# The layer-0 mixer of tiles 0 and 1 as one new sequence, with the MLP begun on tile 0 alone

## What was changed

For layer 0, tiles 0 and 1, the places of all instructions come from new tables (`FIRST`, `LRU0`, `EXTRA`, in microseconds turned into units of place by `early`). The x projection is now first; it and the left half of the output projection run over four banks at once, channel chunk by channel chunk, as their inputs come. The left half of `w_out` is loaded into two places outside the ring (`OUT0`), one of them in the part of X of tile 2. The buffers of tile 1 (`XNT1`, `CAT1`, `XB1`) lie in the part of X of tiles 2 and 3, so these tiles of x are loaded after tile 1's output projection and transposed in stage 1, late. The spatial products stand apart from the u projection. The recurrence steps go channel group by channel group, and the square of the decay moves from ScalarE (a second Exp) to GpSimd (a product). The transposes of x, of the spatial weights and of the sample states are gathered into fewer, larger copies out of PSUM. The RMSNorm for the MLP is done for each tile by itself, and the first two MLP units run on tile 0 (8 groups of 8 matmuls) and then on tile 1 (`HEAD`); the other 14 units and the mixer of tiles 2 to 4 share the rest of stage 1. The diff, cut to its core:

```diff
-    (0, 0): [0.05, 0.65, 2.3, 2.618, 3.55, 5.4, 6.566, 8.352, 8.966],
-    (0, 1): [3.454, 5.15, 6.136, 7.356, 8.006, 8.606, 9.868, 11.6, 12.45],
-    (1, 0): [0.0, 0.515, 1.25, 1.65, 1.7, 4.7, 5.6, 5.75, 6.817],
-    (1, 1): [2.25, 5.95, 6.7, 7.4, 7.45, 8.75, 11.45, 12.864, 13.3],
+    (1, 0): [3.204, 3.604, 4.446, 4.831, 4.851, 7.189, 7.99, 8.137, 8.157],
+    (1, 1): [3.849, 7.944, 8.694, 9.436, 9.456, 10.836, 12.62, 13.158, 14.174],
...
+FIRST = {
+    (0, 0): ((0.05, 10.36), (0.35, 10.36), (0.45, 17.28), (0.75, 17.28), (1.08, 21.74)),
+    (0, 1): ((1.08, 24.82), (1.12, 26.45), (1.6, 26.49)),
...
+LRU0 = {
+    'conv': (39.88, 2.54, 73.95, 2.46),
...
+EXTRA = {
+    'spatial': (51.69, 0.0, 88.36, 0.26),
...
+HEAD = [16.021, 16.65, 18.133, 18.157, 18.6]
...
-XPL = [-9.1, 2.5, 5.0, 5.65]
+XPL = [None, None, 18.893, 18.484]
...
-        XNT1 = XNR[:, 0:4096].rearrange("p (c n) -> p c n", c=8)
-        CAT1 = XNR[:, 4096:8192].rearrange("p (c n) -> p c n", c=8)
+        T2 = [XNR[:, 1024 * i:1024 * (i + 1)].bitcast(F32) for i in range(8)]
+        XNT1, CAT1 = [[X[:, c0 + k // 4, 1024 + 256 * (k % 4):1280 + 256 * (k % 4)].bitcast(BF16) for k in range(8)]
+                      for c0 in (4, 6)]
+        LAST = [[XBR[:, 512 * i:512 * (i + 1)] for i in range(4)],
+                [XNTR[:, 2048:3072].bitcast(F32), XNTR[:, 3072:4096].bitcast(F32),
+                 CATR[:, 0:1024].bitcast(F32), CATR[:, 1024:2048].bitcast(F32)]]
+        XB1 = X[:, 0:4, 1533:2048]
+        OUT0 = [X[:, 0:4, 1024:1280].bitcast(BF16), TR[:, 3072:4096].bitcast(BF16).rearrange("p (k n) -> p k n", k=4)]
...
+        def first(l, t):
+
+            return l == 0 and t < 2
+
+        def early(us):
+
+            return 16 + (us - 104) / 12.0
+
+        def start_at(what, t, n):
+
+            a, b = EXTRA[what][2 * t:2 * t + 2]
+            return early(a + b * n)
...
+            if first(l, t):
+                knots = FIRST[(t, int(x))]
+                for (x0, y0), (x1, y1) in zip(knots, knots[1:]):
+                    if x <= x1 or x1 == knots[-1][0]:
+                        return early(y0 + (x - x0) * (y1 - y0) / (x1 - x0))
...
+        def unit_at(s, i, x):
+
+            if s == 1:
+                return HEAD[4] + (32 - HEAD[4]) * (i + x - 2) / 14
+            return 16 * s + i + x
+
         def mlp_groups(s):
 
             l, g = mlp_of(s)
-            for i in range(16):
+            if s == 1:
+                for n, (ti, i) in enumerate(itertools.product(range(2), range(2))):
+                    for mi in range(4):
+                        yield (HEAD[n] + (HEAD[n + 1] - HEAD[n]) * (0.01 + 0.24 * mi), l, g, 0, 0, i,
+                               i * 4 + mi, mi, (ti, *FT[g][ti]))
+            for i in range(2 if s == 1 else 0, 16):
...
-                    for h in range(2):
+                    for h in (1,) if first(l, t) else (0, 1):
...
         def lru_bufs(l, t, j):
 
-            B = T1 if l == 0 and t < 2 and j >= 2 else T
-            return B[j % 2], B[2 + j % 2], B[4 + j % 2], B[6 + j % 2], cat(l, t)[:, 4 + j, :]
+            if (l, t) == (0, 1) and j >= 2:
+                return *LAST[j - 2], cat(l, t, 4 + j)
+            B = (T1 if j < 2 else T2) if first(l, t) else T
+            return B[j % 2], B[2 + j % 2], B[4 + j % 2], B[6 + j % 2], cat(l, t, 4 + j)
...
+            def even_x(l, t):
+
+                if first(l, t):
+                    yield place(l, t, 4.08)
+                    W = unit_ready(pe, ("x", l, t))
+                    banks = [bank("x_", (l, t, j), aXb, (l, t, j)) for j in range(4)]
+                    for k in range(8):
+                        pe.wait_ge(vXn, ("mix", l, t, k))
+                        for j in range(4):
+                            mm = handle.matmul(banks[j][:, :], W[:, k, j * 128:(j + 1) * 128], xnt(l, t, k),
+                                               start=(k == 0), stop=(k == 7))
+                            if k == 7:
+                                mm.then_inc(*mX.up((l, t, j)))
+                    return
...
+                    pe.wait_ge(dOut, 1)
+                    banks = [bank("o", (l, t, m), vO, (l, t, m)) for m in range(4)]
+                    for k in range(8):
+                        pe.wait_ge(vCat, (l, t, k))
+                        for m in range(4):
+                            mm = handle.matmul(banks[m][:, :], OUT0[k // 4][:, k % 4, m * 128:(m + 1) * 128],
+                                               cat(l, t, k), start=(k == 0), stop=(k == 7))
+                            if k == 7:
+                                mm.then_inc(*mO.up((l, t, m)))
+                for h in (1,) if first(l, t) else (0, 1):
...
+                    order = [(step, j) for some in ((0, 1), (2, 3, 4)) for j in range(4) for step in some]
...
+            def first_norm(t):
+
+                for c in range(8):
+                    yield start_at("xf", t, c)
+                    dve.wait_ge(aRs, ("mlp", 0, t, 1))
+                    for j in (2, 3):
+                        dve.wait_ge(vScan, (0, 0, j, 1))
+                        dve.wait_ge(vCat, (0, 1, j))
+                    gain = FFN0 + c
+                    stt(XN[:, c, 512 * t:512 * (t + 1)], X[:, c, 512 * t:512 * (t + 1)], VECT[:, gain:gain + 1],
+                        RSF0[:, 512 * t:512 * (t + 1)], op0=ALU.mult, op1=ALU.mult).then_inc(*vXf.up((0, 0, c, t)))
...
-                        yield (-13, -11.5, -11, -10.9)[t] + 0.01 * h
-                        if t == 1:
-                            sp.wait_ge(dX[0][h], (0, h))
+                        yield early((1.0, 33.0, 120.0, 124.0)[t] + 0.05 * h)
+                        if t == 1 and h == 0:
+                            sp.wait_ge(dRing[slot_of[units[1][2]]], units[1][2])
                         elif t == 2 and h == 0:
-                            sp.wait_ge(dRing[1], units[1][2])
-                        elif t == 3 and h == 0:
-                            sp.wait_ge(dRing[2], units[2][2])
+                            sp.wait_ge(mO, (0, 1, 7))
+                        elif t == 3:
+                            sp.wait_ge(dX[2][h], (2, h))
...
+            def first_out():
+                yield early(57.0)
+                pool.wait_ge(dX[1][1], (1, 1))
+                pool.wait_ge(mTr, "xs")
+                src = I["w_out"][0].rearrange("(k p) n -> p k n", p=128)
+                for i in range(2):
+                    handle.dma_start(out=OUT0[i], in_=src[:, 4 * i:4 * i + 4, 0:512]).then_inc(*dOut.up(i))
...
+                    yield lru_place(l, t, lru_at(l, t, j, "square"))
+                    _, thr, _, a_, _ = lru_bufs(l, t, j)
+                    pool.wait_ge(aDecay, (l, t, j, 0))
+                    handle.tensor_tensor(thr, a_, a_, ALU.mult).then_inc(*kDecay.up((l, t, j)))
```

More of the change, by code:

```diff
@@ L56 @@
 }
+FIRST = {
+    (0, 0): ((0.05, 10.36), (0.35, 10.36), (0.45, 17.28), (0.75, 17.28), (1.08, 21.74)),
+    (0, 1): ((1.08, 24.82), (1.12, 26.45), (1.6, 26.49)),
+    (0, 2): ((2.08, 38.02), (2.38, 43.9)),
+    (0, 3): ((3.08, 48.56), (3.44, 51.33)),
+    (0, 4): ((4.05, 23.1), (4.2, 32.91)),
+    (0, 6): ((6.08, 58.32), (6.1, 69.8), (6.4, 71.63)),
+    (0, 7): ((7.08, 77.46), (7.88, 83.74)),
+    (1, 0): ((0.05, 50.48), (0.75, 56.88), (1.08, 56.88)),
+    (1, 1): ((1.08, 59.88), (1.12, 59.88), (1.6, 61.83)),
+    (1, 2): ((2.08, 70.55), (2.38, 77.04)),
+    (1, 3): ((3.08, 79.14), (3.44, 82.27)),
+    (1, 4): ((4.05, 63.38), (4.2, 71.55)),
+    (1, 6): ((6.08, 100.4), (6.1, 102.99), (6.4, 103.18)),
+    (1, 7): ((7.08, 107.57), (7.88, 119.45)),
+}
+LRU0 = {
+    'conv': (39.88, 2.54, 73.95, 2.46),
+    'copy': (41.99, 2.79, 76.03, 3.03),
+    'gate': (42.87, 2.92, 77.61, 3.86),
+    'tanh': (42.94, 3.34, 80.22, 3.06),
+    'gx': (47.11, 3.42, 87.23, 3.44),
+    'exp': (54.8, 3.1, 89.71, 2.19),
+    'square': (55.59, 2.16, 89.99, 2.31),
+    'ln': (56.99, 4.0, 91.38, 3.07),
+    'root': (58.84, 3.01, 91.91, 2.47),
+    'b': (59.04, 3.1, 92.37, 3.72),
+    'scan': (58.95, 3.24, 97.78, 2.59),
+    'carry': (61.47, 5.46, 98.93, 2.91),
+}
+EXTRA = {
+    'spatial': (51.69, 0.0, 88.36, 0.26),
+    'bias': (55.21, 0.65, 87.16, 0.07),
+    'product': (53.95, 0.08, 86.4, 1.34),
+    'ugelu': (48.12, 1.41, 81.32, 1.5),
+    'gmul': (72.26, 0.67, 104.25, 0.71),
+    'norm': (80.38, 34.33, 107.98, 33.98),
+    'xf': (101.72, 0.57, 128.62, 0.15),
+    'x': (0.66, 0.37, 45.44, 0.41),
+    'x2': (3.58, 0.87, 50.48, 0.11),
+    'wm': (35.12, 0.0, 41.85, 1.41),
+    'st': (36.39, 0.2, 27.8, 1.3),
+}
+ENDS = {
+    'v': 78.49,
+    'u': 83.0,
+    'x': 67.99,
+    'g': 102.02,
+}
+HEAD = [16.021, 16.65, 18.133, 18.157, 18.6]
 MLPN = {
-    0: [11.6, 12.1, 14.15, 12.456],
-    1: [12.6, 13.1, 14.6, 14.588],
+    1: [12.924, 13.688, 14.613, 14.556],
     2: [13.468, 14.416, 15.244, 15.016],
@@ L288, in h_ready, with unit_end @@
             eng.wait_ge(squarer(sq_index[key]), key)
+        def unit_end(nm, l, z, off):
```

(91 more changed lines are left out.)

306 lines of the change are left out of this document (186 added, 120 removed).

## The computation

```python
D_MODEL = 1024; BATCH = 8; SEQ = 2048; DEPTH = 4; DEC_BATCH = 128; DEC_SEQ = 1
CHUNK = 128; W_A = W_B = 512; H_A = H_B = 8; CONV_W = 4; LRU_C = 8.0; D_FF = 4096

def chunk_spatial_gate(u, v, ws, bs):     # per 128-position chunk and head
    s = einsum('hts,bcshd->bcthd', tril(ws), v) + bs
    return u * s

def causal_conv(x, hist, w, bias):        # width 4, depthwise
    xx = concatenate([hist, x], axis=1)
    return bias + sum(xx[:, k:k + l] * w[k] for k in range(4)), xx[:, -3:]

def rg_lru(xc, h0, wa, ba, wx, bx, lam):
    r = sigmoid(einsum('blhi,hij->blhj', xh, wa) + ba)
    i = sigmoid(einsum('blhi,hij->blhj', xh, wx) + bx)
    log_a = (-LRU_C * r) * softplus(-lam)
    a = exp(log_a)
    bt = sqrt(-expm1(2.0 * log_a)) * (i * xc)
    # h_t = a_t * h_{t-1} + bt_t over the positions

def even_mixer(xn, ...):
    proj = xn @ w_in                      # [u | v | gate | x], 512 columns each
    u = gelu(proj_u); v = rmsnorm(gelu(proj_v), v_norm)
    a_out = chunk_spatial_gate(u, v, sgu_w, sgu_b)
    xc, conv_new = causal_conv(proj_x, conv_hist, conv_w, conv_b)
    hs, h_new = rg_lru(xc, h0, ...)
    y = concatenate([a_out, hs * gelu(proj_gate)], axis=-1) @ w_out

for layer in range(DEPTH):
    x = x + mixer(rmsnorm(x, norm_mix[layer]))   # even layers: even_mixer, odd: causal pooling
    x = x + square(relu(rmsnorm(x, norm_ffn[layer]) @ w1)) @ w2
y = rmsnorm(x, norm_final)
```

## Baseline

| | before |
|---|---|
| median of 2 runs | 2388.49 us (2383.28 to 2393.7) |
| profiled execution: time, span | 2379.45 us, 2377.5 us |
| PE (TensorE matmul) busy | 2292.7 us, 96% |
| DVE (VectorE) busy | 1327.9 us, 56% |
| ACT (ScalarE) busy | 884.1 us, 37% |
| POOL (GpSimd) busy | 755.6 us, 32% |
| granted TensorE clock, mean | 0.986 |

### Its profile

How to read it: one execution, slowest core, us unless ns; L and a number is a source line. 1 busy time by engine, 2 the same in 40 slices (tenths; PEclk the granted TensorE clock), 3 DMA queues, 4 the chain that set the end, 5 groups by cost and what they waited for, 6 DMA issues and landing times.

```text
span 2377.5 us, 40967 instructions; the slowest of 8 cores (2369.1 to 2377.5 us)
## 1 busy us (share of the span) xinstructions
PE 2292.7 (96%) x13292; PEld 1243.0 (52%) x13292; DVE 1327.9 (56%) x2036; ACT 884.1 (37%) x1613; POOL 755.6 (32%) x1006
## 2 busy tenths in 40 slices
PE   6788999999999999999999999999999999999998
PEld 3333444456666444455565444445666644456665
DVE  3666655556756664655454655355675666452324
ACT  3654534433324233344254342353332423232223
POOL 3223223223433443233133322322343343332221
PEclk9889999999999999999999999999999999999999
DMA  9454666575444455465767577567544444445552
GB/s 201 86 72 66 95 90 88 82 119 85 69 73 73 72 74 76 71 90 76 104 89 104 73 98 98 72 98 107 80 72 71 72 71 72 74 71 94 89 103 73
DMA packets 197972, 204.84 MB, mean 86 GB/s; under 512 B 7820, under 2 KB 188852, under 8 KB 197736
## 3 DMA queue, kind: packets, MB, share of 16 engines
q0 software_dynamic: 181056, 179.58, 52.4%
q1 hardware_dynamic: 16424, 22.56, 3.3%
q10 hardware_dynamic: 288, 0.09, 0.0%
HBM read 372.86 MB, written 10.89 MB: 161 GB/s over the span
## 4 chain that ended last, share of the span: by engine, by line
PE 88%; DVE 4%; issue 3%; DMA 2%; ACT 2%; POOL 1%; ACTq 0%; DVEq 0%; SPq 0%; POOLq 0%
PE ps L822 70%; PE ps L741 5%; PE ps L722 2%; PE ps L689 2%; PE ps L641 2%; PE ps L664 2%; DVE XN L1319 1%; PE ps L764 1%; DVE X L1642 1%; DMA sgu_v<-TR 1%; DMA TR<-x_s 1%; PE ps L706 1%; PE ps L566 0%; PE ps L854 0%; PE ps L595 0%
## 5 line engine op out<-in xcount | busy, mean ns | idle before, releaser
L822 PE MATMUL ps<-HT,ring 128*128 128x512 bf16 (+3 forms) x5120 | 920.9, 338 | 2.4 <-DVE X L1642 2.4
L822 PE MATMUL ps<-XN,ring 128*128 128x512 bf16 (+2 forms) x5088 | 918.6, 339 | 1.5 <-ACT RT L1151 0.7
L822 PEld LDWEIGHTS ps<-XN,ring 128*128 128x128 bf16 x5088 | 495.4, 98 | 395.7 <-issue 7.8
L822 PEld LDWEIGHTS ps<-HT,ring 128*128 128x128 bf16 x5120 | 492.8, 98 | 398.0 <-issue 7.2
L1874 POOL TENSOR_TENSOR HT<-RT 128x512 bf16<-128x512 f32 (+2 forms) x480 | 465.9, 976 | 363.5 <-ACT RT L1151 353.9
L1151 ACT ACTIVATE RT<-ps 128x347 f32<-128x347 f32 (+2 forms) x640 | 323.8, 512 | 598.4 <-PE ps L822 576.6
L1642 DVE TENSOR_TENSOR X<-X,ps 128x512 f32<-128x512 f32 (+3 forms) x640 | 366.3, 580 | 240.3 <-PE ps L822 235.0
L1758 POOL DMA_DIRECT2D ring<-ffn_w x128 | 116.3, 908 | 618.8 <-PE ps L822 468.3
L1649 DVE TENSOR_TENSOR HT<-RT 128x512 bf16<-128x512 f32 (+2 forms) x160 | 105.0, 656 | 285.8 <-ACT RT L1151 285.3
L947 ACT ACTIVATE SQF<-X 128x512 f32<-128x512 f32 x224 | 135.2, 624 | 107.2 <-DVE SQF L1301 77.5
L1301 DVE TENSOR_TENSOR SQF<-SQF 128x512 f32<-128x512 f32 x112 | 92.4, 825 | 44.8 <-ACT SQF L947 41.9
(11 more groups left out here) (250 smaller groups left out, 1699.1 us busy)
## 6 DMA issues: line engine op xcount, KB each, us to landing
ring<-ffn_w POOLq DMA_DIRECT2D x128, 1024.0 KB, 9.9
ring<-w_in POOLq DMA_DIRECT2D x28, 1024.0 KB, 10.8
ring<-w_out POOLq DMA_DIRECT2D x14, 1024.0 KB, 10.8
X<-x_p SPq DMA_DIRECT2D x8, 1024.0 KB, 13.8
y_p<-XBUF SPq DMA_DIRECT2D x24, 256.0 KB, 2.2
y_p<-RT SPq DMA_DIRECT2D x8, 256.0 KB, 2.4
pool_s<-st_pool SPq DMA_DIRECT2D x2, 896.0 KB, 18.3
VTM<-sgu_w SPq DMA_DIRECT2D x2, 512.0 KB, 12.2
```

The costliest lines, as they stand in the source:

```text
L822: mm = handle.matmul(PS[b][:, 0:N], W[:, k, mi * 128:(mi + 1) * 128], rhs, start=(k == 0), stop=(k == 7))
```

## Measured

Faster: a run takes 0.97% less time than it did.

| | before | after |
|---|---|---|
| undisturbed times | 2375.8 to 2393.7 us | 2357.4 to 2363.2 us |
| the middle one of them | 2378.9 us | 2358.6 us |
| ratio | | 0.9903, 95% interval 0.9873 to 0.9934 |
| profiled execution: time, span of core 1 | 2379.45 us, 2377.5 us | 2358.48 us, 2355.6 us |
| granted TensorE clock, mean of core 1 | 0.986 | 0.990 |

The kernel is 1% faster: 23 us by the ratio (interval 16 to 30 us), 20 us between the middle times, as two of the eight times of the kernel before (2392.5 and 2393.7 us) pull the ratio. The forecast was 43 us less (2345 us, range 2316 to 2374). In some executions of either kernel the clock of one die or of both falls (to 0.81 as a mean at the lowest) and the time is up to about 450 us longer; every number here is from the others.

A forecast was written before the change was run, and what follows sets the result against it. TensorE is busy 1936.7 of 1958 us from 420 us on, so only some 85 us before that were within reach; 12 + 6 + 9 + 9 + 7 = 43 us less gave 2345 us, 8 times in 10 between 2316 and 2374.

The forecast's parts named there:

- The hole after 54 us: TensorE's 17.4 us of idle time after 54 us should mostly close with the x projection first: about 12 us.
- MLP work on tile 0 alone: Before 200 us, MLP units needing only tile 0's normalization fill the last projection's wait: about 9 of 12.5 us idle.
- The clock: With fewer holes, TensorE's granted clock, slow in the stretches with holes, should give back 9 us.
- The first 54 us: Loading half of x later frees early transfers for weights, one load holding the chain 11.2 us: 6 us gained.
- the time after 200 us: From 200 to 420 us, 7 of 13 us back, as the mixer of tiles 2 and 3 starts later beside the MLP.
- Late loading of tiles 2 and 3 as the danger: Tiles 2 and 3 late for a squeezed mixer; new waits eat everything and 15 us more: 2404 us; slower by over 2% 0.03.

## Review

### Why the forecast of 43 us met a gain of 23

The measured outcome has one main cause: the x projection of tile 0 comes first, and with it the recurrences of tiles 0 and 1 start and end earlier. Their last product ended at 160.7 us before and at 145.8 us after; with the x projection of tile 0 put back behind v and u it ended at 158.1 us, and the kernel took 2370.2 to 2373.4 us instead of 2357.4 to 2363.2. That is 13 us of a gain of 20 between middle times, or 15 us of 23 by the ratios to the kernel before (part of the delay there is a wait of 8.6 us of TensorE ahead of v, for the masked spatial weights; v started at 33.4 us, and at 31.4 us in the kernel before). A smaller part is the new order of stage 1: put alone into the kernel before, it made that kernel 4 us faster between middle times, 7.6 us by the ratio (0.9968, 0.9941 to 0.9995). That the two add up to the whole wasn't tried in one kernel, and the intervals of the ratios are 5 to 7 us to either side.

The forecast was 2345 us and the middle of the undisturbed times 2358.6. Its gain of 43 us is twice the measured one; the time is nearer than that because the forecast started from 2388.5 us, the middle of two executions, where the eight undisturbed ones have 2378.9. That is luck. Term by term, on core 1, the forecast had 12 + 6 + 9 + 9 + 7 us, and the windows give 12.7 of idle time from 54 to 100 us, 4.3 before it, 7.7 from 150 to 200 us, 2.6 of clock and 0.8 of idle time after 200 us, less 9.5 from 100 to 150 us, for which the forecast had no term: 18.6 us, of 21.9 by which the core's span fell.

Step by step:

- **The hole after 54 us would give 12 us.** Right in size: TensorE's idle time from 54 to 100 us fell from 17.4 to 4.7 us, because convolution and recurrence of tile 0 run beside the v and u projections. But what runs early is missing later: the output projection of tile 0, which stood at 130.0 to 145.6 us beside tile 1's recurrence, ran at 93.6 to 115.3 us, before that recurrence came to its decay steps. The lead of 16.4 us of TensorE work at 100 us was 7.5 us at 142 us and 18.1 us at 200 us, when the kernel before had been through its own waits.
- **A new hole that the forecast didn't have.** From 100 to 150 us the idle time rose from 2.3 to 11.8 us, most of it at 119 to 140 us, while the recurrence of tile 1 goes through ScalarE and GpSimd, one channel group after the other. The forecast took each hole by itself and summed what each gives back; it should have followed the chain recurrence of tile 0, recurrence of tile 1, output projection, norm, MLP. That step, a sum of holes closed without one for the hole that opens, is the largest of those that failed, at 9.5 us. With the gate projection placed ahead of the sums of squares at which TensorE stood, it ran 7 us earlier, 11.2 us of idle time came behind it, and the kernel took 2359.4 to 2365.5 us: the order of TensorE's queue isn't the cause. With the decay squared by ScalarE it took 2357.0 to 2360.3 us, and the MLP then waited 5.0 us for VectorE: shortening one of the chains doesn't close the hole. Which of them would have to be shortened together stays open, and so does the order of ScalarE's queue, in which the gelu of the gate stands behind all decay steps.
- **MLP work on tile 0 alone would give 9 us.** Wrong. The idle time from 150 to 200 us did fall, from 12.5 to 4.8 us, but not by this: with no MLP work before the end of tile 1's output projection it was 4.2 us, and the kernel took 2353.4 to 2355.2 us, no longer than with it. TensorE is filled, but with work that only changes places with the output projection, whose end (167.6 us, against 157.8 without the mixing) sets when tile 1's norm is ready. In that kernel each tile still has its own normalization; what that alone is worth wasn't tried.
- **The clock would give back 9 us.** Mis-sized: the loss up to 420 us fell from 21.3 to 18.7 us, 2.6 us, 6.4 less than forecast. The slow stretches went where the holes went: the loss fell by 6.8 us in the stretches from 54 to 100 and from 150 to 200 us, and rose by 4.2 us before 54 and from 100 to 150 us. In the new hole the granted clock was 0.50, the 1.2 GHz level, from 122 to 132 us; from 119.3 us TensorE waited 3.4 us and then 4.9 us, with one matmul between. The clock was back at 0.99 (the 2.4 GHz level) from 132 us, with TensorE busy since 128.2. The 32 matmuls of the gate projection took 8.8 us there and 7.1 us where they were placed ahead of the hole.
- **The first 54 us would give 6, the time after 200 us 7 us.** The first gave 4.3 us of idle time, of which the lower clock (0.87 for 0.91) took 1.8 back; what was won besides is which work is done by then. From 200 to 420 us idle time and clock loss were 13.3 us and stayed at 12.6, in other places, and the lead in work stayed too (18.1 and 19.0 us), so that term is 6 us short; the new order of stage 1 showed its gain mostly before, at 193 to 200 us, where TensorE no longer meets tile 2's sums of squares between the first MLP groups.
- **Late loading of tiles 2 and 3 as the danger.** It didn't come: the transposes ran from 198.6 us on between MLP groups, and the longest wait of TensorE after 200 us was 2.7 us.

Part of the chain in the hole is two table loads of ScalarE, ahead of the first Exp and ahead of the gelu, 1.28 us each in the trace. The Trainium skill, ScalarE: Activation LUTs, section What ACT_TABLE_LOAD costs, has 1283 ns for the load and a drain of about 1380 ns with it. The load agrees; no drain shows here, as the step before the load ends at 119.96 us and the Exp starts at 121.28.

### What to carry to other kernels

Don't add up only the idle time that a change removes: when work is moved into one hole, ask what it was covering where it stood, and follow the longest chain of dependent steps through all engines; here 13 of 20 us came from starting that chain earlier. Filling a wait with work of the next stage is worth something only if it doesn't delay what ends the wait. In a queue that runs in order, look for waits of a later tile's small sums in front of ready products (4 to 8 us here with the new order of stage 1, and nothing with the gate projection moved ahead of tile 0's sums). And compare two kernels by the work done by a given time as well as by busy shares, with each kind of matmul weighed at the same clock.

### What the runs showed of the hardware that was not expected

GpSimd's square of a 128x512 f32 tile took 1.04, 1.51, 1.51 and 2.04 us for the four groups of tile 1, and VectorE's scan of the same size 2.06 us at 129.91 us, while a square of 1.51 us ran, and 1.28 us at 133.11 us, beside the square of 2.04 us. With the squares on ScalarE all four scans of tile 1 took 1.28 us. So the cost of the GpSimd step that the change brings in isn't one number, and spans on GpSimd are rough; what lengthens it was not tried.
